# A fused trunk kernel: four of 24 modulation weight units of layer 1 move from layer 1's routing stage to layer 0's first one

## What was changed

The 24 units of layer 1's `w_mod` were split over three routing stages as 8, 12 and 4 (vectors 0 and 1; 2 to 4; 5). After the change they are split over the two routing stages of layer 0 as 12 and 12 (vectors 0 to 2; 3 to 5), and the routing stage of layer 1 has none. The number of units, their matmuls and their bytes stay the same.

```diff
-MOD_PARTS = {("route", 0, 1): (0, 2), ("route", 0, 0): (2, 5), ("route", 1, 1): (5, 6)}
-MOD_W = MOD_UNITS // 6
-
-
 def next_mod(stage):
-    return list(MOD_PARTS).index(stage) if stage in MOD_PARTS else None
-
-def mod_units(stage):
-    s0, s1 = MOD_PARTS.get(stage, (0, 0))
-    return MOD_W * (s1 - s0)
+    return {("route", 0, 1): 0, ("route", 0, 0): 1}.get(stage)
...
-            ... "route": WQ_UNITS + last_mod(stage) + mod_units(stage), "experts": NK}
+            ... "route": WQ_UNITS + last_mod(stage) + MOD_UNITS // 2 * (next_mod(stage) is not None), "experts": NK}
...
# SyncE, the stream into the ring
-                        s0, s1 = MOD_PARTS[st]
-                        stream(u + WQ_UNITS + last_mod(st), a["w_mod"][1, MOD_W * s0:MOD_W * s1], MOD_W * (s1 - s0))
+                        stream(u + WQ_UNITS + last_mod(st), a["w_mod"][l + 1, MOD_UNITS // 2 * half:MOD_UNITS // 2 * (half + 1)], MOD_UNITS // 2)
...
# PE
-                        mod_rows(u + WQ_UNITS + last_mod(st), 1, MOD_W * s0, MOD_W * (s1 - s0), 4, cond1)
-                        mod_columns(1, s0, s1, mrow1, 2)
+                        mod_rows(u + WQ_UNITS + last_mod(st), l + 1, MOD_UNITS // 2 * half, MOD_UNITS // 2, 4, cond1)
+                        mod_columns(l + 1, 3 * half, 3 * half + 3, mrow1, 2)
...
# ACT
-                        mod_rows(u + WQ_UNITS + last_mod(st), mrow1, MOD_W * s0, MOD_W * (s1 - s0), 4)
+                        mod_rows(u + WQ_UNITS + last_mod(st), mrow1, MOD_UNITS // 2 * half, MOD_UNITS // 2, 4)
...
# DVE, in ("route", 0, 1), before the normed input of the next routing stage
                         mod_tables(0, 5, 6, ps[:, 3, 10 * KD:12 * KD], 3)
-                        mod_tables(1, 0, 2, ps[:, 2, 0:4 * KD], 4)
+                        mod_tables(l + 1, 0, 3, ps[:, 2, 0:6 * KD], 4)
                         normed(next_route(st), rs2, 256, h2T, 0, lambda k, s: gain[:, l, 1, k, s:s + 1], h_scaled)
...
# DVE, at the end of a routing stage (half is 1, and before also 2)
-                        mod_tables(1, s0, s1, ps[:, 2, 2 * s0 * KD:2 * s1 * KD], 4 + half)
+                        mod_tables(l + 1, 3 * half, 3 * half + 3, ps[:, 2, 6 * half * KD:6 * (half + 1) * KD], 4 + half)
```

More of the change, by code:

```diff
@@ L161, in units_of @@
     return {"mod": EARLY, "front": FRONT_UNITS + LATE * (stage[1] == 0), "s5": (3 if stage[1] else 4) * S5_ITER, "ret": DIST_UNIT,
-            "merge": MERGE_UNITS + OUT_UNITS, "route": WQ_UNITS + last_mod(stage) + mod_units(stage), "experts": NK}.get(stage[0], 0)
+            "merge": MERGE_UNITS + OUT_UNITS, "route": WQ_UNITS + last_mod(stage) + MOD_UNITS // 2 * (next_mod(stage) is not None), "experts": NK}.get(stage[0], 0)
 def first_units():
```

## What the kernel has to compute

```python
for i in range(DEPTH):                        # DEPTH = 2
    mod = jax.nn.silu(c) @ w_mod[i] + b_mod[i]      # (1024) @ (1024 x 6144)
    mod_c = jax.nn.silu(c_ctx) @ w_mod[i] + b_mod[i]
    sh1, sc1, g1, sh2, sc2, g2 = jnp.split(mod[:, None, :], 6, axis=-1)
    h = _modulate(_rmsnorm(x, norm1_g[i]), sh1, sc1)
    y, yc = _mixer(h, hc, ...)                # state space and retention branches
    x = x + g1 * y
    h2 = _modulate(_rmsnorm(x, norm2_g[i]), sh2, sc2)
    x = x + g2 * _peer(h2, ...)               # top-16 of 128^2 experts, 8 heads
    # the context stream goes through the same, except in the last layer
return _rmsnorm(x, final_norm_g)

def _peer(...):                               # per token: "route", then the experts
    qr = (tb @ w_q).reshape(t, PEER_HEADS, 2, half)
    s = jnp.einsum('thsk,hsnk->thsn', qr, sub_keys)
    top_s, top_i = lax.top_k(s, PEER_TOPK)
    ...                                       # top 16 of the sums, softmax, experts
```

## Where the time went without the edit

| | |
|---|---|
| median of 3 runs | 3024.7 us |
| the runs | 3022.04 to 3026.04 us |
| profiled execution: time, span | 3024.7 us, 3022.9 us |
| mean granted TensorE clock | 0.965 |
| PE busy | 2798.3 us (93%) |
| DVE busy | 2350.8 us (78%) |
| ACT busy | 1400.0 us (46%) |
| DMA | 646.30 MB, mean 214 GB/s |
| chain that ended last | PE 77%, DVE 19%, ACT 2% |

### Profiler output for the unedited kernel

The page is one execution under the profiler, slowest core; times in us unless marked ns, Lnnn a source line. Parts: engine busy times, 40 slices in busy tenths (PEclk is TensorE's granted clock), DMA queues, the critical chain, the costliest instruction groups (busy, mean ns, idle before and its releaser), DMA issues.

```text
span 3022.9 us, 51783 instructions
## 1 busy us (share of the span) xinstructions
PE 2798.3 (93%) x18129; PEld 2460.4 (81%) x18129; DVE 2350.8 (78%) x4576; ACT 1400.0 (46%) x2215; POOL 317.7 (11%) x384
## 2 busy tenths in 40 slices
PE   6999999768899999999999998989974999999998
PEld 5778877547899999999999997878864888888887
DVE  5487555999877777777777776786679998988887
ACT  4343531229744444444444444333424766666664
POOL 0000000006311111111111110000004100000010
PEclk8999999879999999999999999999987999999999
DMA  6522223552478787887777774233340588888886
GB/s 244 209 88 92 90 100 109 237 223 108 164 251 294 253 295 262 288 284 264 252 250 251 252 253 167 104 103 108 136 168 29 190 321 313 317 322 310 318 314 219
DMA packets 166295, 646.30 MB, mean 214 GB/s; under 512 B 15632, under 2 KB 51632, under 8 KB 127024
## 3 DMA queue, kind: packets, MB, share of 16 engines
q1 hardware_dynamic: 137056, 434.15, 41.1%
q0 software_dynamic: 29136, 210.81, 18.8%
HBM read 626.12 MB, written 18.74 MB: 213 GB/s over the span
## 4 chain that ended last, share of the span: by engine, by line
PE 77%; DVE 19%; ACT 2%; issue 1%; DMA 1%; DVEq 0%; SPq 0%; ACTq 0%
PE ps L857 76%; DVE hot L2453 3%; DVE hot L2448 2%; DVE hot L2451 1%; DVE topi L2342 1%; DVE topi L2350 1%; DVE sc L2344 1%; DVE top L2347 1%; DVE top L2339 1%; DVE loP L2007 1%; DVE gst L2161 0%; DVE rs L1907 0%; DVE besti L2350 0%; DMA xT<-in_x_t 0%; DVE cand L2356 0%
## 5 line engine op out<-in xcount | busy, mean ns | idle before, releaser
L857 PE MATMUL ps<-h2a,ehi 128*128 128x384 f32 x2048 | 521.7, 335 | 1.4 <-DVE elo L2463 1.4
L1869 ACT ACTIVATE ehi<-ring 128x1024 fp32r<-128x1024 f32 x256 | 271.4, 1060 | 361.4 <-PE ps L857 361.0
L2498 DVE TENSOR_TENSOR elo<-ring,ehi 128x1024 fp32r<-128x1024 f32 x256 | 312.9, 1222 | 108.5 <-ACT ehi L1869 108.4
L857 PEld LDWEIGHTS ps<-h2a,ehi 128*128 128x128 f32 x2048 | 373.1, 188 | 11.7 <-DVE elo L2463 1.9
L857 PE MATMUL ps<-h2b,ehi 128*128 128x192 f32 x2048 | 346.6, 272 | 1.8 <-DVE elo L2463 1.8
L795 POOL DMA_INDIRECT gbuf<-in_expert_rows,gidx x192 | 181.6, 946 | 1584.0 <-DVE yg L2486 1466.9
L857 PE MATMUL ps<-h2a,elo 128*128 128x384 f32 x1024 | 343.7, 336 | 0.0
L857 PEld LDWEIGHTS ps<-h2b,ehi 128*128 128x128 f32 x2048 | 320.0, 191 | 13.2 <-DVE elo L2463 2.1
L2463 DVE TENSOR_TENSOR elo<-ring,ehi 128x1024 fp32r<-128x1024 f32 x256 | 311.6, 1218 | 6.2 <-ACT ehi L1842 6.2
L857 PE MATMUL ps<-h2b,elo 128*128 128x192 f32 x1024 | 281.0, 274 | 0.0
L1842 ACT ACTIVATE ehi<-ring 128x1024 fp32r<-128x1024 f32 x256 | 269.0, 1052 | 4.4 <-DMA ring<-in_experts 4.4
(11 more groups left out here) (425 smaller groups left out, 5343.0 us busy)
## 6 DMA issues: line engine op xcount, KB each, us to landing
ring<-in_experts SPq DMA_DIRECT2D x512, 512.0 KB, 5.1
ring<-in_w_mod SPq DMA_DIRECT2D x48, 1024.0 KB, 7.0
ring<-in_w_side SPq DMA_DIRECT2D x24, 1024.0 KB, 5.0
ring<-in_w_front SPq DMA_DIRECT2D x12, 1024.0 KB, 6.7
ring<-in_w_merge SPq DMA_DIRECT2D x16, 768.0 KB, 4.4
ring<-in_w_q SPq DMA_DIRECT2D x12, 1024.0 KB, 4.9
gate_scratch<-spill SPq DMA_DIRECT2D x48, 256.0 KB, 2.0
gateA<-gate_scratch SPq DMA_DIRECT2D x4, 3072.0 KB, 19.4
```

Of the source, the lines that this page charges most:

```text
L857: return pe.matmul(out, w, x, start=start, stop=stop, **k)
L1869: act.activation(ehi[:, 2 + k % 2, :], ring[:, (u + k) % RING, DM:2 * DM], ACT.Copy).then_inc(vhi_ready, 1)
L2498: v.tensor_tensor(elo[:, r, DM:2 * DM], ring[:, r, DM:2 * DM], ehi[:, 2 + b, :].bitcast(F32), ALU.subtract).then_inc(vlo_ready, 1)
```

## Timing with the edit

Run time went up by 0.52%.

| | before | after |
|---|---|---|
| median of 5 runs | 3024.7 us (3022.04 to 3026.04) | 3039.0 us (3038.27 to 3043.46) |
| ratio | | 1.0052, 95% interval 1.0040 to 1.0063 |
| profiled execution: time, span | 3024.7, 3022.9 us | 3044.0, 3042.2 us |
| mean granted TensorE clock | 0.965 | 0.961 |

What follows compares the result with a forecast made beforehand. VectorE's chain of waits was taken to bound the routing stages, hiding TensorE's work up to 4.8 us slack. Units 10.0 plus columns 1.9 or 6.7 minus 4.8; halfway 3024.7 + 9.5 = 3034.2, said 3033.5 us, range 3029.5 to 3038.5.

Steps and rivals of the forecast that it cites:

- What caused the loss: First routing stage of layer 0: added units and columns outrun TensorE's 4.8 us slack, so VectorE waits 7.1 or 11.9 us.
- Nothing back from layer 1: Layer 1's routing stage: removing its four units gives almost nothing, as TensorE idles 41.22 us there waiting for VectorE.
- The price of the added units: First routing stage of layer 0: four more units cost 10.0 us, at the first eight's 2.49 us each.
- slow case: First routing stage of layer 0: at clock 0.50, 217 ns a column, 48 columns take 10.4 us, 6.7 more.
- The price of the columns: First routing stage of layer 0: 48 columns instead of 32 add 1.9 or 6.7 us, depending on TensorE's granted clock.
- fast case: First routing stage of layer 0: at clock 0.94, 117 ns a column, 48 columns take 5.6 us, 1.9 more.
- the lean: Columns in layer 0's first routing stage: slightly favoured the faster clock, giving 3033.5 us instead of the halfway 3034.2 us.

## Looking back

### Why the prediction had the cause right and the size wrong

**What caused the loss: right.** In the first routing stage of layer 0 VectorE reads the modulation columns in its program order, right before it writes the normed input of the next routing stage. Before the change TensorE finished these columns 4.8 us ahead of it. The change put four more 1 MB weight units and 16 more columns in front of that point, and VectorE now waits 13.4 us in the profiled run; the stretch with layer 0's routing stages grew by 13.5 us and the median by 14.3 us. Three of the other stretches of the profiled runs stayed within 0.1 us; the part ahead of the routing stages (2.3 us more, but it varies by 5.4 us between two runs of the kernel before) and the mixer of layer 1 (3.5 us more, see below) did not. With the four units added in front of that point and layer 1's stage left as it was, the kernel took 3040.5 us against 3025.3 us.

**Nothing back from layer 1: right.** The prediction said that the four units taken out there were off the path, because TensorE idled 41.2 us waiting for VectorE. With these units left out and none added anywhere, the kernel took 3024.5 us against 3025.3 us (ratio 0.9995, interval 0.9985 to 1.0004), and TensorE's wait grew to 47.6 us.

**The price of the added units: right; the eight ahead of them took longer.** Eight units had taken 19.93 us, so four more were put at 10.0 us. After the change the last four took 9.98 us in one profiled run and 9.95 us in another, and 9.90 us in the kernel that only adds them. That the average of the eight gave this was partly luck: its steps ran from 1.66 to 3.38 us. What the sum left out is that the eight units themselves vary: 19.93 us in the first profiled run of the kernel before, 20.6 us in its second, 21.5 us with the four units left out of layer 1, and 21.6 and 22.1 us in the two profiled runs after. So the twelve took 31.5 us in the first profiled run after, 11.6 us more than the eight had, and the wait became 1.6 us longer than the prediction's slow case had it. The mechanism was right, the pace of these units is that of their transfers: with a quarter of the bytes in the last four, five units ran in 6.30 us, 1.26 us each, and the wait was 4.8 us. While they stream, the core moves 418 to 428 GB/s with its DMA engines full. The Trainium skill, page "Perfetto Trace Analysis", section "Roofline", puts the bound of a core's 16 DMA engines at about 435 GB/s together; this trace agrees, at 423 GB/s in most windows. So hardly a faster pace could be hoped for.

**The price of the columns: the failed step.** The prediction gave two cases, 5.6 us for the 48 columns at the high clock and 10.4 us at the low one, leaned to the faster and said 3033.5 us, with a top of 3038.5 us. Both profiled runs of the changed kernel had the slow case, 10.40 us, at a granted clock of 0.50, the 1.2 GHz level: 4.8 us more than the fast case has. In the kernel that only adds the units they took 8.06 us. What stood against the lean could be read before: the second routing stage, whose 12 streamed units are the pattern that the change brings to the first, had its 48 columns at 0.50 and 10.40 us already, as it did in all eight profiled runs. The 117 ns a column that the fast case rested on came from one profiled run; another of the same kernel had 148 ns, and with the four units left out of layer 1 and eight units here it was 218 ns. The slow case with the measured time of the twelve units gives 11.6 + 6.7 - 4.8 = 13.5 us, and 3024.7 + 13.5 = 3038.2 us, close to the 3039.0 us measured. This closeness is in part luck: the profiled run with these figures took 3044.0 us, as it has 5.8 us more outside the routing stages too, and no trace of this kernel shows the wait in a run near its median. The miss of the range was small: its top was 3038.5 us, and 19 executions of the changed kernel lie between 3035.0 and 3047.5 us.

**Why the clock is low there.** Between 548 and 580 us TensorE works in bursts of 1.07 to 1.94 us with gaps up to 1.9 us in which it waits for a transfer or a copied row, and the granted clock moves between 0.50 and 1.00 from one 5 us window to the next. The Trainium skill, page "TensorE: Matmul & The Clock Gate", section "HAM oscillation — how this bites in real kernels", tells of a kernel whose short bursts of matmuls between waits for transfers keep falling back to half the clock. The trace shows such swings here, but that kernel's waits were about 3 to 5 us, and whether the cause is the same isn't shown. During the 48 columns TensorE was busy without a gap, 5.00 of 5 us, and the granted clock stayed at 0.50. With eight units a low clock cost at most 0.1 us: with the four units left out of layer 1 the columns took 218 ns each and ended at 574.76 us, and VectorE's pair of tables began at 574.55 us and took 0.50 us instead of 0.40. Behind twelve units every extra nanosecond of a column is paid.

**What the order is worth.** Both terms belong to what stands last in the stage. With the 32 columns of the first two vectors made ahead of the last four units, the four units took 5.9 us together instead of about 10, only 2.2 us of columns stood behind them, and the kernel took 3033.6 us instead of 3039.0. Another way stays untested: the input that VectorE writes right behind the wait is scaled with layer 0's gain and doesn't read the awaited table of layer 1. Only the order of the program puts the wait ahead of it, and no run moved that table behind it.

**Left open.** The mixer of layer 1 took 3.4 us more in both profiled runs of the changed kernel (339.5 and 339.2 against 336.0 and 335.9 us), but not in the kernel that only adds the units (335.9 us) nor with 32 of the columns ahead of the last four units (336.4 us). It begins at a gap of 1.9 and 2.1 us in which TensorE waits for nothing that the profile shows, followed by 64 matmuls at a clock of 0.55 and 0.52 that take 3.68 instead of 2.09 us. The change edits nothing in that stage; no run tells what makes the gap, nor whether it comes by chance.

### What to carry to other kernels

Work hidden beneath another engine is free only up to the slack at the point where that engine reads its result. Read the slack in the trace (when the producer ends, when the consumer reads), and price everything in front of it by the stage that already has the new pattern, here the second routing stage with its 12 units. A price that follows TensorE's clock needs more than one profiled run, and when a stream of weights feeds a point with no slack, put the small work that needs only the first weights ahead of the last ones, where it hides beneath their transfer.

### What the runs showed of the hardware that I had not expected

- The same 128x2 matmul with its weight load took from 117 to 218 ns on average over a group of 32 or 48, in the same place of the program: 117 and 148 ns in two profiled runs of one kernel, 168 ns with the addition alone, 217 ns in both of the changed kernel. In the second routing stage, behind the same kind of stream, 48 of them took 10.40 us (217 ns each) in all eight profiled runs.
- In the changed kernel these matmuls kept TensorE busy for 5.00 of 5 us from 580 to 585 us, and the granted clock was 0.50 all the same.
- The part of the program ahead of the routing stages, identical in all kernels here, took between 455.7 and 461.2 us; the gates and experts of layer 0 took 1193.5 or 1193.6 us in seven of eight profiled runs, and 1194.9 us in the eighth.
